# Output projection in two whole halves of columns, with the router of the tile ahead inside it

### Which function is being tuned?

```python
merged = jax.nn.sigmoid(gc) * (yc @ w_branch[0]) + jax.nn.sigmoid(ga) * (ya @ w_branch[1])
h = layer_norm(ALPHA * x + merged @ w_out, ln1_g, ln1_b)
p_group = jax.nn.softmax(x @ w_group + b_group, axis=-1)        # x is h here
p_g, g_idx = lax.top_k(p_group, 1)
top_vals, top_idx = lax.top_k(jnp.take_along_axis(x @ w_router + b_router, in_group, axis=1), 2)
# per expert: out += gate * ((silu(a) * b) @ wd),  a, b = split(x @ wgu)
y = layer_norm(ALPHA * h + out, ln2_g, ln2_b)
```

### Which lines change?

From the second tile on, all 24 products of the first half of the columns are made before those of the second half. The tile ahead is turned before the last three products of the first half, and its router products run inside the second half; `prefix` follows one tile earlier. VectorE sums each half with the residual and takes its statistics when that half is out, and does the picking of the tile ahead between the two halves. The table holds token numbers counted backwards from a bound, so that an empty place reads as out of bounds without a step of its own. In the expert stage the second block's rows are turned after the first block's sixth product, and four `keep_busy` products go.

```diff
             def out_rows(b):
                 wait(pe, taken, b - 1)
+                rows = slice(P * b, P * (b + 1))
+                strips = [(bank[b % 2][x][:], slice(512 * x, 512 * (x + 1))) for x in range(2)]
+                if b > 0:
+                    for x, (out, cols) in enumerate(strips):
+                        for k in range(KT):
+                            if x == 0 and k == KT - 1:
+                                turn_h(b - 1)
+                            if x == 1 and k == 2:
+                                router(b - 1)
+                            pe.matmul(out, m_hi[:, k, rows], w_hi[:, k, cols], start=(k == 0), stop=False)
+                            pe.matmul(out, m_lo[:, k, rows], w_hi[:, k, cols], start=False, stop=False)
+                            last = pe.matmul(out, m_hi[:, k, rows], w_lo[:, k, cols], start=False, stop=(k == KT - 1))
+                        last.then_inc(out_done, 1)
+                    return
                 for k in range(KT):
-                    if k == 6 and b > 0:
-                        turn_h(b - 1)
...
             for b in range(TB):
                 out_rows(b)
-                if b > 0:
-                    router(b - 1)
                 if b == 0:
                     pe.wait_ge(consts_done, 1)
-                if b > 1:
-                    prefix(b - 2)
+                if b > 0:
+                    prefix(b - 1)
             pe.wait_ge(taken, TB - 1)
-            table(0)
-            table(1)
-            keep_busy(9)
+            for b in range(TB - 2):
+                table(b)
+            keep_busy(5)
             turn_h(TB - 1)
             router(TB - 1)
-            keep_busy(5)
-            prefix(TB - 2)
-            table(2)
-            keep_busy(6)
+            table(TB - 2)
+            keep_busy(11)
             prefix(TB - 1)
             keep_busy(4)
-            table(TB - 2)
             table(TB - 1)
             keep_busy(22)
...
+            def sums(b, x):
+                v.wait_ge(out_done, 2 * b + x + 1)
+                if x == 0:
+                    v.wait_ge(x_loaded[b % 2], 16 * (b // 2 + 1))
+                p, cols = pre[:, b % 2, :], halves[x]
+                last = v.scalar_tensor_tensor(p[:, cols], x_rows[:, b % 2, cols], ALPHA, bank[b % 2][x][:], ALU.mult, ALU.add)
+                if x == 1:
+                    last.then_inc(taken, 1)
+                v.drain()
+                v.bn_stats(stats[:, 6 * x:6 * x + 6], p[:, cols])
+                v.drain()
...
+            sums(0, 0)
+            sums(0, 1)
             norm(0)
             for b in range(1, TB):
-                norm(b)
+                sums(b, 0)
                 if b > 1:
                     select(b - 2, b - 1)
                 pick(b - 1)
+                sums(b, 1)
+                norm(b)
+            select(TB - 2, TB - 1)
             pick(TB - 1)
...
-            select(TB - 2, TB)
+            select(TB - 1, TB)
...
-            v.tensor_scalar(empty[:], bank_table[:, 0:2 * EXPERTS], 0.0, float(NONE), ALU.is_equal, ALU.mult)
-            v.drain()
-            v.scalar_tensor_tensor(token[:, 0:EXPERTS], bank_table[:, EXPERTS:2 * EXPERTS], -1.0, empty[:, EXPERTS:2 * EXPERTS], ALU.add, ALU.add).then_inc(token_ready, 1)
+            v.tensor_scalar(token[:, 0:EXPERTS], bank_table[:, EXPERTS:2 * EXPERTS], -1.0, float(TOK), ALU.mult, ALU.add).then_inc(token_ready, 1)
...
-            def gate_up(j, par):
+            def gate_up(j, par, between=None):
                 pe.wait_ge(x_lo_done, 2 * j + 2)
                 wait(pe, act_done, j - 1)
                 for k in range(KT):
+                    if k == 2 and between is not None:
+                        between()
...
             def body(j, n, par, first, left):
-                gate_up(j, par)
+                gate_up(j, par, (lambda: turn_rows(j + 1, n, 1)) if first else None)
...
                 turn_rows(j0, j0 // 2, 0)
                 if j0 == 0:
                     keep["keep_busy"](7)
-                turn_rows(j0 + 1, j0 // 2, 1)
-                if j0 == 0:
-                    keep["keep_busy"](4)
```

More of the change, by code:

```diff
@@ L1083, in route @@
         place, of_block = sb("place", [P, TB, 2, P]), sb("of_block", [P, TB, 2, 2 * EXPERTS])
-        empty = sb("empty", [P, 2 * EXPERTS])
         choice, token = keep["choice"], keep["token"]
@@ L1099, in route @@
             "picked", "shifted_ready", "both_ready", "prefixed", "blocks_placed", "placed", "table_done", "token_ready", "consts_done"))
-        exp_done, weights_ready = sem("exp_done"), sem("weights_ready")
+        exp_done, weights_ready, rows_zeroed = sem("exp_done"), sem("weights_ready"), sem("rows_zeroed")
         SMALL = 16 * 7
@@ L1141, in out_rows @@
                 wait(pe, taken, b - 1)
+                rows = slice(P * b, P * (b + 1))
[12 more added lines that the diff above has]
+                    return
                 for k in range(KT):
-                    if k == 6 and b > 0:
-                        turn_h(b - 1)
-                    rows = slice(P * b, P * (b + 1))
-                    strips = [(bank[b % 2][x][:], slice(512 * x, 512 * (x + 1))) for x in range(2)]
                     pe.wait_ge(split_hi, k + 1)
@@ L1153, in out_rows @@
                         last = pe.matmul(out, m_hi[:, k, rows], w_lo[:, k, cols], start=False, stop=(k == KT - 1))
-                last.then_inc(out_done, 1)
+                last.then_inc(out_done, 2)
             def turn_h(b):
@@ L1239, in scalar @@
                 if b == TB - 1:
-                    act.wait_ge(out_done, TB)
+                    act.wait_ge(out_done, 2 * TB)
                     act.wait_ge(keep["up_in"][0], 16)
@@ L1270, in blocks @@
                 for n in range(2):
-                    for x, which in enumerate((TB * n + b, b)):
+                    for x, which in enumerate((TB * n + b, TB + b)):
                         last = g.tensor_scalar(of_block[:, b, n, EXPERTS * x:EXPERTS * (x + 1)], const[:, C_EXPERT:C_EXPERT + EXPERTS],
@@ L1274, in blocks @@
                 last.then_inc(blocks_placed, 1)
-            for b in range(TB - 2):
+            for b in range(TB - 1):
                 blocks(b)
-            g.wait_ge(out_done, TB)
-            g.memset(keep["rows"][:], 0.0)
-            blocks(TB - 2)
+            g.wait_ge(out_done, 2 * TB)
+            g.memset(keep["rows"][:], 0.0).then_inc(rows_zeroed, 1)
+            g.wait_ge(rows_zeroed, 1)
             g.wait_ge(h_stored[0], 48)
@@ L1296, in vector @@
             v.memset(shifted[:], 0.0)
-            v.tensor_scalar(choice_id[:], const[:, C_TOKEN:C_TOKEN + 2 * TB], 1.0, None, ALU.add)
+            v.tensor_scalar(choice_id[:], const[:, C_TOKEN:C_TOKEN + 2 * TB], -1.0, 2.0 * TOK, ALU.mult, ALU.add)
             v.memset(keep["eps2"], EPS)
@@ L1301, in vector @@
             halves = [slice(512 * x, 512 * (x + 1)) for x in range(2)]
+            def sums(b, x):
[9 more added lines that the diff above has]
+                v.drain()
             def norm(b):
-                v.wait_ge(out_done, b + 1)
-                v.wait_ge(x_loaded[b % 2], 16 * (b // 2 + 1))
                 p = pre[:, b % 2, :]
-                for strip, cols in enumerate(halves):
-                    last = v.scalar_tensor_tensor(p[:, cols], x_rows[:, b % 2, cols], ALPHA, bank[b % 2][strip][:], ALU.mult, ALU.add)
-                last.then_inc(taken, 1)
-                v.drain()
-                for x, cols in enumerate(halves):
-                    v.bn_stats(stats[:, 6 * x:6 * x + 6], p[:, cols])
-                v.drain()
                 v.bn_aggr(mv[:], stats[:]).then_inc(var_ready, 1)
@@ L1390, in vector @@
             v.wait_ge(table_done, 1)
-            v.tensor_scalar(empty[:], bank_table[:, 0:2 * EXPERTS], 0.0, float(NONE), ALU.is_equal, ALU.mult)
-            v.drain()
-            v.scalar_tensor_tensor(token[:, 0:EXPERTS], bank_table[:, EXPERTS:2 * EXPERTS], -1.0, empty[:, EXPERTS:2 * EXPERTS], ALU.add, ALU.add).then_inc(token_ready, 1)
-            v.scalar_tensor_tensor(choice[:, 0:EXPERTS], bank_table[:, 0:EXPERTS], -1.0, empty[:, 0:EXPERTS], ALU.add, ALU.add)
+            v.tensor_scalar(token[:, 0:EXPERTS], bank_table[:, EXPERTS:2 * EXPERTS], -1.0, float(TOK), ALU.mult, ALU.add).then_inc(token_ready, 1)
+            v.tensor_scalar(choice[:, 0:EXPERTS], bank_table[:, 0:EXPERTS], -1.0, 2.0 * TOK, ALU.mult, ALU.add)
             v.tensor_copy(over[:], bank_c[:, 0:EXPERTS * (TB + 1)].rearrange("p (b e) -> p b e", e=EXPERTS))
```

### What does the profiler show before the change?

How to read it: one execution, slowest core, us unless ns; L and a number is a source line. 1 busy time by engine, 2 the same in 40 slices (tenths; PEclk the granted TensorE clock), 3 DMA queues, 4 the chain that set the end, 5 groups by cost and what they waited for, 6 DMA issues and landing times. The chain is left out here.

```text
span 1179.0 us, 20110 instructions
## 1 busy us (share of the span) xinstructions
PE 1151.9 (98%) x7145; PEld 1021.2 (87%) x7145; DVE 738.6 (63%) x1353; ACT 597.0 (51%) x1007; POOL 87.3 (7%) x91
## 2 busy tenths in 40 slices
PE   8999999999999999999999999899999999999997
PEld 8999999999999999899988999787788888888863
DVE  3326355365454653646555865656999999889945
ACT  3233343433434334343465733313688888888952
POOL 0000000000000000000000000011222222222113
PEclk9999999999999999999999999999999999999999
DMA  6623425325252152432623335722799999999916
GB/s 203 170 78 106 113 64 153 94 58 147 76 151 76 53 151 79 137 94 59 168 73 88 102 103 186 257 90 104 276 372 353 361 357 375 374 368 376 372 60 267
DMA packets 178484, 210.64 MB, mean 179 GB/s; under 512 B 14054, under 2 KB 141543, under 8 KB 178428
## 3 DMA queue, kind: packets, MB, share of 16 engines
q1 hardware_dynamic: 155440, 188.07, 48.2%
q10 hardware_dynamic: 13644, 10.77, 2.9%
q0 software_dynamic: 9344, 11.03, 2.7%
HBM read 200.19 MB, written 32.71 MB: 198 GB/s over the span
## 5 line engine op out<-in xcount | busy, mean ns | idle before, releaser
L349 PE MATMUL bank_u<-x_hi,w_hi 128*128 128x320 f32 (+1 forms) x1024 | 326.6, 319 | 0.4 <-DVE x_lo L788 0.4
L350 PE MATMUL bank_u<-x_lo,w_hi 128*128 128x320 f32 (+1 forms) x1024 | 318.9, 311 | 0.0
L351 PE MATMUL bank_u<-x_hi,w_lo 128*128 128x320 f32 (+1 forms) x1024 | 318.0, 311 | 0.0
L349 PEld LDWEIGHTS bank_u<-x_hi,w_hi 128*128 128x128 f32 x1024 | 192.5, 188 | 8.6 <-issue 7.1
L350 PEld LDWEIGHTS bank_u<-x_lo,w_hi 128*128 128x128 f32 x1024 | 192.9, 188 | 0.0
L351 PEld LDWEIGHTS bank_u<-x_hi,w_lo 128*128 128x128 f32 x1024 | 192.7, 188 | 0.0
L783 DVE TENSOR_TENSOR w_lo<-w_raw,w_hi 128x1024 fp32r<-128x1024 f32 x80 | 97.8, 1222 | 114.7 <-ACT w_hi L554 114.0
L554 ACT CAST w_hi<-w_raw 128x1024 fp32r<-128x1024 f32 x80 | 83.5, 1043 | 42.0 <-issue 28.3
L1550 PE MATMUL banks<-w_hi_space,xT_hi 128*128 128x512 f32 x256 | 102.5, 400 | 0.0
L1552 PE MATMUL banks<-w_hi_space,xT_lo 128*128 128x512 f32 x256 | 99.9, 390 | 0.0
L1551 PE MATMUL banks<-w_lo_space,xT_hi 128*128 128x512 f32 x256 | 99.8, 390 | 0.0
(11 more groups left out here) (294 smaller groups left out, 2164.4 us busy)
## 6 DMA issues: line engine op xcount, KB each, us to landing
w_raw<-in_w_in SPq DMA_DIRECT2D x64, 512.0 KB, 4.2
first_up<-in_w_gate_up SPq DMA_DIRECT2D x16, 2048.0 KB, 12.4
second_up<-in_w_gate_up SPq DMA_DIRECT2D x16, 2048.0 KB, 12.4
first_down<-in_w_down SPq DMA_DIRECT2D x16, 1024.0 KB, 11.8
second_down<-in_w_down SPq DMA_DIRECT2D x16, 1024.0 KB, 11.5
k_cache<-in_cache_k SPq DMA_DIRECT2D x16, 512.0 KB
v_cache<-in_cache_v SPq DMA_DIRECT2D x16, 512.0 KB
w_raw<-in_w_branch SPq DMA_DIRECT2D x16, 512.0 KB, 4.4
```

The costliest lines, as they stand in the source:

```text
L349: pe.matmul(out, w_hi[:, u % 2, k, :], x_hi[:, k, cols], start=(k == 0), stop=False)
L350: pe.matmul(out, w_hi[:, u % 2, k, :], x_lo[:, k, cols], start=False, stop=False)
L351: last = pe.matmul(out, w_lo[:, u % 2, k, :], x_hi[:, k, cols], start=False, stop=(k == KT - 1))
```

### How long did it take before?

| what | value |
|---|---|
| time, median of 3 runs | 1181.52 us (1181.49 to 1182.6) |
| span of the profiled execution | 1179.0 us |
| TensorE / VectorE / ScalarE busy | 98% / 63% / 51% of the span |
| VectorE and ScalarE in the last tenths of the span's expert stage | 8 to 9 tenths each |
| DMA in the expert stage | 353 to 376 GB/s, 9 tenths busy or more |
| second tile's products on TensorE | from 756.86 us; its 36th ends and the turn of the first tile's rows starts at 765.25 us |
| first tile's last projection product ends | 757.02 us |
| last tile's projection ends, `memset` of the rows starts | 811.6 us |
| gather of the first expert's rows issued / turned on TensorE | 829.86 us / 833.83 us |
| first expert's first product | 838.50 us |

### Faster or slower?

Run time stayed within half a per cent, up by 0.34%.

The changed kernel takes 1186.11 us (median of 9 runs, 1182.83 to 1188.38) against 1181.52 us. These two medians lie 4.6 us apart; the ratio on record is 1.0034, 95% interval 1.0026 to 1.0043, so about 4.0 us slower, and that is the figure used from here on. The profiled execution itself took 1187.53 us, with a span of 1185.7 us; it is one of the longer ones, so its stage times are read as differences inside the span and not as the loss.

The account below looks back on a forecast made before the run. The prediction took VectorE's chain to bound the end of routing, and VectorE to pace the experts' start. Last projection +3.7, tail -3.5, so token list +0.2; plus 1.4 gives +1.6 us, some perhaps absorbed: 1182.8 us, range 1178.8 to 1185.6.

Parts of the forecast that it names:

- slower by over 0.2%: Whole kernel: outcome given chance 0.28, beside 0.56 for within 0.2% and 0.16 for faster by over 0.2%.
- the term that made most of it: Start of the expert stage: second block's rows, turned six products later, reach VectorE about 1.4 us later.
- The fourth tile's router and one more prefix: Routing, before the last projection ends: 1.7 us for the router and 0.5 for the prefix.
- the first turn waits once: Routing: TensorE reaches the first turn before the first tile's rows are normalized, about 1.5 us of waiting, once.
- later tiles just fit: Routing: after the wait at the first tile's turn, the turns of later tiles just fit.
- VectorE's tail behind the last projection shrinks by 3.5 us, to 13.7: End of routing: VectorE's chain from last projection to token list, 17.2 us before, shrinks to some 13.7.
- the token list comes 0.2 us later: End of routing: last projection 3.7 us later, tail 3.5 us shorter, so the list comes about 0.2 us later.
- VectorE waits 1.4 us longer for the second block's rows: Start of the expert stage: rows come about 1.4 us later, and VectorE has nothing else in its order.
- its later splits and loads move the end with it: Expert stage: VectorE's later splits and the loads they release move with its 1.4 us delay; loads may absorb some.
- The first products start about 2 us earlier: Start of the expert stage: TensorE's first products start about 2 us earlier, but VectorE, not TensorE, paces these microseconds.
- the sum of +1.6 us: Whole kernel: 0.2 us from the token list plus 1.4 from the second block's rows; loads may absorb some.

### Why was the prediction wrong in its largest term?

The prediction said 1182.8 us, 1.3 us more than before; measured were 4.0 us more. The direction came out and the size did not: the loss is three times the forecast, at the very end of the stated range (1185.5 us by the ratio, while the median of 1186.11 lies beyond it), and "slower by over 0.2%" had been given 0.28. The direction is luck in the main, since the term that made most of it costs nothing that the runs show.

The loss has two causes of about equal size. The larger, which the prediction did not see, is a wait of TensorE in the expert stage and the fall of its clock behind it. The change of the expert stage alone made the kernel before 2.2 us slower (1.0019, 1.0007 to 1.0030). It starts the first products early while the first activations come late, so TensorE stands for 2.44 us, and in the profiled execution the granted clock then fell from 2.4 to 1.2 GHz (1.00 to 0.50) for some 3.5 us. With nine products that nothing reads in that wait, all else equal, the kernel took 1181.53 us beside 1181.53 before (0.9999, 0.9990 to 1.0008). The Trainium skill (TensorE: Matmul & The Clock Gate, section "What's actually happening") says that an idle array's clock is gated from 2.4 down to 1.2 GHz. The traces agree as to the two levels; which wait brings the fall they leave open.

The size is not fully accounted for. The fall made the fourth block's rows 1.6 us late at VectorE where it came, and 3.5 us at half clock withhold at most some 1.75 us of TensorE's work (an estimate from that trace); of the four profiled executions with this wait two show the fall, and that of the changed kernel is not one of them. The interval of the 2.2 us (0.8 to 3.5) leaves room for less.

The other cause is the changed routing: alone it cost 1.8 us (1.0015, 1.0003 to 1.0027), and with TensorE's waits in it filled as well 1.7 us (1.0014, 1.0004 to 1.0025), at a mean clock as before. So the clock is not seen to be its price. With it the last projection ends later, the token list comes later and the first gather takes longer; which of these is paid for stays open.

Point by point:

- *The fourth tile's router and one more prefix now precede the end of the last projection, and the first turn waits once; together 3.7 us.* Right. TensorE waited 1.63 us for the first tile's rows where 1.5 was said. From VectorE's first sum of the stage to its first sum of the last tile it took 58.31 instead of 54.53 us: 3.8 more. (From the start of the second tile's products, 757.40 us and 756.86 before, it is 4.15 more.) That later tiles just fit was right too.
- *VectorE's tail behind the last projection shrinks by 3.5 us, to 13.7.* Nearly: 14.2, a gain of 3.0 us.
- *So the token list comes 0.2 us later, and the routing costs that much.* The list was nearly right, its price was not. It came 1.65 us later in the profiled execution, of which 0.9 us lay ahead of the first sum already (758.04 instead of 757.13 us, a load's landing; it lay between 757.13 and 759.12 in the ten profiled executions, without order by kernel). That leaves 0.7 us. But the routing's share of the time is 1.7 to 1.8 us. The prediction took the token list for the only way from the last projection to the experts; the last tile's stored rows and the second expert's loads go the other way, through the normalized rows, which came 3.5 us later (819.77 instead of 816.27 us), and the first gather ran into those loads. With the old expert stage the first block's lo part came 1.7 us later behind the first sum (79.8 instead of 78.1 us), which is the size of the routing's share. Whether that lateness is what the end pays is not settled: with the second expert's weights loaded early, the rows were turned 3.7 to 3.9 us behind the gather's issue instead of 4.95 and 5.4, and the lo part with the old expert stage came only 0.3 us late, but the time did not fall measurably (1.0013 beside 1.0015 with the old expert stage, 1.0035 beside 1.0034 with the new, each with an interval of 1 us or more either way).
- *VectorE waits 1.4 us longer for the second block's rows, and its later splits and loads move the end with it.* The wait was right, 1.70 instead of 0.26 us; its price was wrong. With the same wait (1.71 us) and TensorE's wait filled, the kernel was not slower (0.9999, 0.9990 to 1.0008). The delay of VectorE is there, but no more than 0.9 us of it can reach the end, and none is seen to.
- *The first products start about 2 us earlier, but VectorE paces these microseconds.* True, and the consequence was missed: the early start only moved TensorE's wait to a later place. TensorE waited 2.48 us for the activations instead of 0.41, with four filling products gone. The prediction weighed waits of TensorE as time only, though the kernel had products in it whose sole use is to fill them.

So the sum of +1.6 us had a term of 1.4 that is not seen to cost anything, a term of 0.2 that was about 1.8, and lacked one of about 2.2 for TensorE's new wait.

### What carries over to other kernels?

A change that starts an engine earlier, without what it needs next coming earlier too, moves its wait; on TensorE look at where the new wait lies and what the granted clock does behind it before counting the start as gain. Products that fill waits are part of the schedule: when work moves, count again how many are needed, and where. And where a later stage is paced by several engines and loads together, a delay of one of them that the trace shows need not reach the end; put the one cause back by itself before believing it.

### What did the runs show of the hardware?

A wait of TensorE was followed by a fall of the granted clock from 1.00 to 0.50 in some executions, and not in others with the same wait:

| wait of TensorE | how long | profiled executions | with a fall |
|---|---|---|---|
| ahead of the first projection, in every kernel | 3.50 or 3.51 us | 10 | 10 |
| ahead of the first activations, second block's rows turned late and the wait not filled | 2.44 to 2.48 us | 4 | 2, for some 3.5 us |
| ahead of the last tile's turn, changed routing, the wait not filled | 1.41 to 1.42 us | 5 | 1, for some 7 us |
| ahead of the first tile's turn, changed routing | 1.26 to 1.63 us | 4 | none |
| ahead of the closing products, for a late transfer | 2.43 and 2.71 us | 2 | 2, for some 4 us |

In the changed kernel's own profile the waits of 1.42 and 2.48 us were not followed by a fall, the closing one was. Why one execution falls and another not, the runs do not tell. Over all runs, the median of the mean clocks was 0.994 to 0.996 in the four kernels that turn the second block's rows late without filling the wait, and 0.997 in the two that fill it; the fall ahead of the first projection is in all of them.
